# Weight tiles split into high and low parts half a tile at a time, in a two-layer mLSTM / HGRN2 step

## The diff under test

Each tile's two splits are issued in two halves of its k blocks (8 and 8, or 6 and 6), each counted by itself. VectorE waits for the half that it reads; TensorE waits for the first half, takes its products, then waits for the second. The counts in the other waits are doubled. The first two tiles of the HGRN2 output projection still wait for both halves.

```diff
@@ load_tile
-            need(sp, lo_done, freed if isinstance(it, int) else sp.snap(freed))
+            need(sp, lo_done, 2 * freed if isinstance(it, int) else sp.snap(2 * freed))
@@
+        def half_of(ph, half):
+            return slice(half * ph.k * P // 2, (half + 1) * ph.k * P // 2)
+
         def split_high(act, ph, it, s):
             n = ph.base + it * ph.per + s
             act.wait_ge(raw_landed[s % ph.ring], ph.landed(it, s) * 16)
             need(act, gemm_done, n - 1)
-            act.activation(w_hi[:, s % 2, 0:ph.k * P], raw[:, s % ph.ring, 0:ph.k * P],
-                           ACT.Copy).then_inc(hi_done, 1)
+            for half in range(2):
+                part = half_of(ph, half)
+                act.activation(w_hi[:, s % 2, part], raw[:, s % ph.ring, part], ACT.Copy).then_inc(hi_done, 1)
 
         def split_low(dve, ph, it, s):
             n = ph.base + it * ph.per + s
-            dve.wait_ge(hi_done, n + 1)
-            dve.tensor_tensor(w_lo[:, s % 2, 0:ph.k * P], raw[:, s % ph.ring, 0:ph.k * P],
-                              w_hi[:, s % 2, 0:ph.k * P].bitcast(F32), ALU.subtract).then_inc(lo_done, 1)
+            for half in range(2):
+                part = half_of(ph, half)
+                dve.wait_ge(hi_done, 2 * n + half + 1)
+                dve.tensor_tensor(w_lo[:, s % 2, part], raw[:, s % ph.ring, part],
+                                  w_hi[:, s % 2, part].bitcast(F32), ALU.subtract).then_inc(lo_done, 1)
@@ products
-            pe.wait_ge(lo_done, n + 1)
-            product_steps(pe, ph, s, range(ph.k), hi, lo, before_k).then_inc(gemm_done, 1)
+            for half in range(2):
+                pe.wait_ge(lo_done, 2 * n + half + 1)
+                ks = range(half * ph.k // 2, (half + 1) * ph.k // 2)
+                last = product_steps(pe, ph, s, ks, hi, lo, before_k)
+            last.then_inc(gemm_done, 1)
@@ first two tiles of the HGRN2 output
-                pe.wait_ge(lo_done, H_OUT.base + s + 1)
+                pe.wait_ge(lo_done, 2 * (H_OUT.base + s + 1))
```

## The computation

```python
D_MODEL = 2048; FF_DIM = 5632
def swiglu_ffn(h, w_up, w_down):
    a, u = jnp.split(h @ w_up, 2, axis=-1)
    return (jax.nn.silu(a) * u) @ w_down

for i in range(2):                        # 0: mLSTM, 1: HGRN2
    h = rms_norm(x, norm_mix_g[i])
    proj = h @ w_in                       # q, k, v, o (mLSTM) or q, f, i, g (HGRN2)
    ...                                   # chunked recurrence
    x = x + (mixed * gate(proj)) @ w_out
    x = x + swiglu_ffn(rms_norm(x, norm_ffn_g[i]), ffn_w_up[i], ffn_w_down[i])
```

## Baseline

| | |
|---|---|
| time, median of 3 (lowest, highest) | 3281.2 us (3278.58, 3282.91) |
| profiled execution: time, span | 3280.78 us, 3279.3 us |
| TensorE products busy | 3201.8 us (98%) |
| VectorE busy | 1778.3 us (54%) |
| ScalarE busy | 1155.3 us (35%) |
| TensorE busy from 700 to 1200 us (feed-forward) | 500.00 of 500 us, granted clock 1.00 |
| TensorE busy from 1700 to 2200 us (mostly HGRN2 projection) | 489.05 of 500 us, granted clock 0.99 |
| start to start of products, 900 to 915 us, tile boundaries included | 0.147 us |
| shares of the chain that ended last: PE, DVE, ACT | 90%, 5%, 3% |

### Profiler output for the unedited kernel

One profiled execution on the slowest core, in us unless ns is written; L12 is line 12 of the kernel. 1 busy time (PEld: TensorE's weight loads), 2 busy tenths in 40 slices (PEclk: granted clock), 3 DMA queues, 4 the chain that ended last, 5 costly groups with the idle time before them and its releaser, 6 DMA issues.

```text
span 3279.3 us, 54117 instructions
## 1 busy us (share of the span) xinstructions
PE 3201.8 (98%) x21904; PEld 3152.9 (96%) x21904; DVE 1778.3 (54%) x2619; ACT 1155.3 (35%) x1242; POOL 79.2 (2%) x135
## 2 busy tenths in 40 slices
PE   7999999999999999999999999998999999999998
PEld 6999998999999999999999999988999999999998
DVE  6455555545435544455677777765555445544554
ACT  4333333422223322224454445433333222222233
POOL 2000000000000000000000000000000000000000
PEclk9999999999999999999999999999999999999999
DMA  6445454555555555555544545444555555555544
GB/s 146 135 141 166 121 169 124 143 150 149 154 147 148 151 146 151 151 138 147 148 137 137 141 132 140 131 116 132 147 152 148 148 152 149 146 154 145 149 134 116
DMA packets 856557, 470.10 MB, mean 143 GB/s; under 512 B 10424, under 2 KB 846144, under 8 KB 856480
## 3 DMA queue, kind: packets, MB, share of 16 engines
q1 hardware_dynamic: 846144, 433.22, 48.3%
q0 software_dynamic: 10144, 35.74, 3.5%
q10 hardware_dynamic: 192, 0.06, 0.0%
HBM read 447.46 MB, written 21.53 MB: 143 GB/s over the span
## 4 chain that ended last, share of the span: by engine, by line
PE 90%; DVE 5%; ACT 3%; issue 1%; DMA 1%; DVEq 0%; SPq 0%; ACTq 0%; POOL 0%; POOLq 0%
PE bank L335 28%; PE bank L337 27%; PE bank L336 27%; DVE w_lo L325 2%; PE bank L1538 2%; ACT w_hi L319 1%; DVE arena L1267 1%; PE bank L1441 1%; PE bank L1577 0%; DVE raw L997 0%; PE bank L1421 0%; DVE arena L1209 0%; PE bank L1590 0%; DMA arena<-in_mlstm_w_in_dram 0%; PE bank L1357 0%
## 5 line engine op out<-in xcount | busy, mean ns | idle before, releaser
L335 PE MATMUL bank<-h_hi,w_hi 128*128 128x320 f32 x4608 | 1450.2, 315 | 21.3 <-DVE w_lo L325 20.4
L337 PE MATMUL bank<-h_hi,w_lo 128*128 128x320 f32 x4608 | 1423.8, 309 | 0.0
L336 PE MATMUL bank<-h_lo,w_hi 128*128 128x320 f32 x4608 | 1423.5, 309 | 0.0
L325 DVE TENSOR_TENSOR w_lo<-raw,w_hi 128x2048 fp32r<-128x2048 f32 (+1 forms) x416 | 935.5, 2249 | 498.0 <-ACT w_hi L319 498.0
L319 ACT ACTIVATE w_hi<-raw 128x2048 fp32r<-128x2048 f32 (+1 forms) x416 | 780.3, 1876 | 746.3 <-PE bank L337 741.0
L335 PEld LDWEIGHTS bank<-h_hi,w_hi 128*128 128x128 f32 x4608 | 866.1, 188 | 39.1 <-DVE w_lo L325 27.9
L336 PEld LDWEIGHTS bank<-h_lo,w_hi 128*128 128x128 f32 x4608 | 866.3, 188 | 0.2
L337 PEld LDWEIGHTS bank<-h_hi,w_lo 128*128 128x128 f32 x4608 | 865.1, 188 | 0.0
L335 PE MATMUL bank<-g_hi,w_hi 128*128 128x320 f32 x1920 | 600.1, 313 | 15.5 <-DVE w_lo L325 8.2
L336 PE MATMUL bank<-g_lo,w_hi 128*128 128x320 f32 x1920 | 596.1, 310 | 0.0
L337 PE MATMUL bank<-g_hi,w_lo 128*128 128x320 f32 x1920 | 596.0, 310 | 0.0
(11 more groups left out here) (282 smaller groups left out, 1647.0 us busy)
## 6 DMA issues: line engine op xcount, KB each, us to landing
raw<-in_ffn_w_up_dram SPq DMA_DIRECT2D x176, 1024.0 KB, 5.6
raw<-in_ffn_w_down_dram SPq DMA_DIRECT2D x64, 1024.0 KB, 6.0
raw<-in_hgrn_w_in_dram SPq DMA_DIRECT2D x64, 1024.0 KB, 6.2
raw<-in_mlstm_w_in_dram SPq DMA_DIRECT2D x48, 1024.0 KB, 6.0
raw<-in_ffn_w_down_dram SPq DMA_DIRECT2D x32, 768.0 KB, 5.1
raw<-in_mlstm_w_out_dram SPq DMA_DIRECT2D x16, 1024.0 KB, 6.2
raw<-in_hgrn_w_out_dram SPq DMA_DIRECT2D x16, 1024.0 KB, 6.0
raw<-in_state_mlstm_C_dram POOLq DMA_DIRECT2D x8, 1024.0 KB, 8.3
```

The lines of the kernel that those rows point to most:

```text
L325: dve.tensor_tensor(w_lo[:, s % 2, 0:ph.k * P], raw[:, s % ph.ring, 0:ph.k * P], w_hi[:, s % 2, 0:ph.k * P].bitcast(F32), ALU.subtract).th ...
L335: pe.matmul(out, tile_hi, hi[:, k, :], start=(k == 0), stop=False)
L336: pe.matmul(out, tile_hi, lo[:, k, :], start=False, stop=False)
L337: last = pe.matmul(out, tile_lo, hi[:, k, :], start=False, stop=(k == ph.k - 1))
```

## A guess before measuring

TensorE was taken to bound the kernel. Short waits (11.4 + 4.4 us), about 2 us of the rest and up to 2 us from each of three long waits made about 23 us, counted as 19: 3262 us, between 3254 and 3274.

## On the chip

New time over old: 0.9898, so faster.

The kernel takes 3248.09 us (median of 4 runs, 3246.15 to 3248.34) against 3282.05 us before in the same comparison: 34.0 us less, ratio 0.9898 with a 95% interval of 0.9883 to 0.9914. The forecast was 3262 us, and the range ended at 3254: right in direction, too small in size. The profiled execution has a span of 3246.8 us (before: 3279.3), at the same mean granted clock, 0.993.

What follows compares the result with a forecast made beforehand.

Steps and rivals of the forecast that it cites:

- short waits: TensorE's brief waits for low parts in the mLSTM and HGRN2 projections, 11.4 + 4.4 us, should vanish.
- two more small ones: Waits for low parts elsewhere, outside both projections and the first feed-forward's start: about 2 us of 6.2 should vanish.
- three long ones: TensorE's longest waits for low parts, two placed as the first feed-forward begins (6.6 us): up to 2 us less each.
- the deduction: Some waits come back as others once TensorE runs ahead, so 19 us is counted instead of about 23.
- where the change acts: Only where a product's first weight load waits for its tile's low part, 28.6 us; nothing in the feed-forward stretches.
- the lead: In a tile's split on ScalarE and VectorE, the first half is ready 1.96 us earlier than the whole.
- The feared side: Mixers paced by VectorE's and ScalarE's own work: 112 tiles x 0.27 us, 30 us more, 3311 us; slower 0.05.

## Review

### Why the direction was right and the size too small

**The main cause.** TensorE waited for the low parts of weight tiles, mostly once or twice per head of the two projections, and halves let it start about 1.9 us sooner. The weight loads waited 37.1 us for low parts before and 7.7 us after; the mLSTM projection became 13.0 us shorter and the HGRN2 projection 9.7 us, of the 32.5 us between the two profiled executions. With the halves in these two projections alone the kernel took 3259.57 us instead of 3282.17, 22.6 of the 34.0 us by which the medians differ. The forecast counted 19 us: short waits in the two projections (15.8), two more small ones (2) and three long ones (6 at most), 23.8 together and written as about 23, less 4 for waits that would come back. The mechanism was right; two terms of this sum were mis-sized, the short waits and the deduction.

**What sets a head's time.** In the mLSTM projection a chain runs from TensorE's small products ahead of a head's third tile (the first line below) through VectorE and ScalarE to the fourth tile's split. It is seen in the chain of the kernel before, from 350 to 363 us (start, us, what):

```profile
353.16 0.34 PE bank L1393 x3
...
354.07 1.26 DVE raw L997 x3
...
355.41 0.49 ACT arena L608
355.90 0.33 ACT arena L609
...
356.24 0.53 ACT L610
...
357.53 0.23 ACT spread L612
357.76 0.47 ACT arena L613
358.23 1.81 ACT w_hi L319
...
360.06 2.30 DVE w_lo L325
```

TensorE waits at its end, and what it waits at the third tile in between makes the head no longer. So what the split of this one tile takes, from ScalarE's start to the first usable low part, comes off the head one to one. The column of the split is read off the traces, ScalarE's start to the end of VectorE's instruction that TensorE waits for; the column of the head is the mean of six:

| splits | split, us | head, us |
|---|---|---|
| both whole (before) | 4.23 | 57.72 |
| both in halves, TensorE waits for both | 3.44 | 56.83 |
| ScalarE whole, VectorE in halves, TensorE starts on the first | 3.16 | 56.64 |
| both in halves, TensorE starts on the first (the change) | 2.31 | 55.79 |

The split is 0.79, 1.07 and 1.92 us shorter, the head 0.89, 1.08 and 1.93 us. Neither half of the change does it alone: without TensorE's early start the kernel took 3266.57 us, 15.6 less than before; without ScalarE's halves 3259.25 us, 22.9 less; with both 34.0 less. The two do not add up, mostly since an HGRN2 head has only 0.63 us to give (38.85 to 38.22 us), and either part takes most of that (38.51 and 38.33 us).

**Right: where the change acts.** That the feed-forward stretches would give nothing was right but for small gains: TensorE was busy for all of 960 us after, at one product in 0.1465 us, second wait included. The 2.1 us that the first feed-forward became shorter lie in few places: 0.9 us at the first tile of the HGRN2 projection, which ends it, 0.9 us at six tiles of its last group (12 k blocks, 0.14 us each) and 0.4 us at its third tile.

**Right: the lead.** A first half ready 1.96 us earlier was estimated from the two sizes of split that the trace held, and the split of the mLSTM head's fourth tile became 1.92 us shorter. The two gaps of a head there sum to about 2.0 us (1.46 us at the fourth tile, 0.56 at the third), so the lead does not quite cover them: 0.24 us between starts is left at the fourth tile, against 0.147.

**Right in size: the long waits.** Three long waits were to lose up to 2 us each. They went from 4.03, 2.58 and 4.19 us to 1.61, 1.51 and 2.28 us: 5.4 us, against at most 6; the first lost 2.4 us. It was misplaced: the forecast put it where the first feed-forward begins, but it stands at the fourth tile of the mLSTM output, at 541 us, 96 us ahead of it. The clock was not in the sum: behind the first wait about ten products had run at the lower clock, and 1.2 us came on top when they no longer did, while behind the third wait the lower clock lasted longer and took 1.0 us back.

**Wrong: the size of the short waits.** That the short waits of the two projections (11.4 + 4.4 us) should vanish was right but for 0.2 us at each mLSTM head, but 15.8 us was not what they cost. The two stages became 22.7 us shorter. Two heads, 0.7 us, were outside the stretch that was read. The sum took the idle time shown before a product, and that counts from the drawn end of the product before, 0.31 us after its start, though the next can start after 0.147 us; so each wait is shown about 0.16 us short, and behind small products by more (0.37 shown, 0.61 us a head gained). The weight-load rows of the same trace had 37.1 us in 37 waits beside 28.6 us in 32, and 22.9 us in the two projections, of which 1.3 are left. In every kernel here the fall of the weight loads' wait came closer than the products' to the fall of the span of the same executions:

| kernel | products' wait falls by, us | weight loads' wait falls by, us | span falls by, us |
|---|---|---|---|
| halves in the HGRN2 projection alone | 5.5 | 7.2 | 8.7 |
| halves everywhere, but TensorE waits for the whole tile | 13.6 | 14.3 | 15.0 |
| halves in both projections | 17.6 | 21.7 | 21.4 |
| the change, but ScalarE splits whole tiles | 16.3 | 21.8 | 20.5 |
| the change | 23.2 | 29.4 | 32.5 |

The Trainium skill's page "Perfetto Trace Analysis", section "Identifying the Most-Contended Engine", calls the busy share of matmuls a poor measure of how near a kernel is to its limit, because pipelined matmuls look smaller in a trace, and would go by the share of peak arithmetic and by the busy share of the weight loads instead. The trace agrees as far as busy time goes: the products were busy 7.6 us less after the change (3201.8 to 3194.2 us), though their number was the same, 21904, and the weight loads 1.0 us less (3152.9 to 3151.9). That the weight loads' rows also size waits better is what the five kernels above show.

**Wrong: the discount.** Of 23 us, 4 were taken off since some waits were to come back as others once TensorE runs ahead. With the whole change next to none came back in the projections (1.3 us are left in the weight loads' rows), the lead being nearly as long as both gaps of a head together. The mechanism exists, however: with ScalarE's splits left whole the lead was about 1.1 us, the mLSTM head's third tile lost its gap, and the fourth tile's wait shrank by only 0.53 us, as TensorE came there 0.56 us sooner. What decides is the lead against the sum of a head's gaps, not whether TensorE runs ahead.

**The feared side.** A cost of 30 us, if the added 0.27 us a tile on ScalarE and VectorE paced the mixers, did not show. By their busy time ScalarE's splits took 0.09 and VectorE's 0.07 us more a tile (two halves on VectorE 2.34 us where the whole took 2.27), and the HGRN2 stage fell to 38.22 us a head.

**What stays open.** In the two profiled executions the span fell by 32.5 us and the weight loads' waits for low parts by 29.4 us; about 3 us are not in these rows. Most of it is found. The starts of the HGRN2 heads give 8.8 us where the weight loads' rows have 7.8. The first HGRN2 tile started 1.05 us after the product ahead of it and now starts 0.15 us after; the rows name no cause for this wait, but the tile's low part was done at 1569.15 us and its first product started at 1569.25; the wait was still there (0.91 us) with halves and TensorE waiting for the whole tile, and gone where TensorE started on the first half, so it was a wait for the low part too. The last HGRN2 head's wait for VectorE's other work fell from 4.8 to 4.0 us. Why the lower clock lasted longer at the HGRN2 output after the change was not traced. The other 1.5 us of the 34.0 is the difference between medians and the two profiled executions, and lies within the scatter of the kernel before (3278.58 to 3283.38 us).

### What to carry to other kernels

When a pipelined engine waits, size the wait by the distance between instruction starts with and without it, or by the weight loads' rows, not by the idle time drawn between products; waits too short to be listed can still add up to microseconds per stage. If a producer chain of two engines ends in the consumer's wait, cut the chain's last links in halves and let the consumer start on the first: the gain per round is the lead, up to the sum of the round's gaps, and an intermediate step that frees only one of two waits in a round may move time into the other.

### What the hardware showed that was not expected

A wait that passes in the middle of a tile cost TensorE nothing that can be seen: 0.1465 us per product with twice as many waits for low parts in 960 us. And halving was cheap on both engines: 1.045 us for a half against 1.913 us for a whole on ScalarE, 1.219 against 2.292 us on VectorE. Two halves drawn one by one are 0.18 and 0.15 us longer than a whole, but they overlap when they follow one another: over 832 halves ScalarE's splits were busy 819.2 instead of 780.3 us and VectorE's 964.0 instead of 935.5 us, 0.09 and 0.07 us more per tile.

What a long wait of TensorE costs was not the wait alone. Behind a wait of 4.03 us in the kernel before, the products started 0.27 us apart for 3 us, at a granted clock of 0.50 instead of 1.00; with the wait at 1.61 us they did not. It was not the wait's length alone that decided: behind the same wait of 2.58 us at the first feed-forward the clock was 1.00 in the kernel before and 0.50 with halves in the HGRN2 projection alone.
